# A transposed copy of the input, a first weight unit in four tiles, and a zero-one scatter matrix in a two-layer decoder trunk

**Trace summary.** One profiled execution on the slowest core, in us unless ns is written; L12 is line 12 of the kernel. 1 busy time (PEld: TensorE's weight loads), 2 busy tenths in 40 slices (PEclk: granted clock), 3 DMA queues, 4 the chain that ended last, 5 costly groups with the idle time before them and its releaser, 6 DMA issues.

```text
span 1633.9 us, 21702 instructions
## 1 busy us (share of the span) xinstructions
PE 1606.2 (98%) x7565; PEld 1331.2 (81%) x7565; DVE 1261.5 (77%) x1240; ACT 1063.4 (65%) x1114; POOL 35.1 (2%) x56
## 2 busy tenths in 40 slices
PE   8999999999999999999999999999999999999997
PEld 6888788887888877888888888888888888888885
DVE  5664765545655587888888888988888888898986
ACT  5566554444666655776776776776776776776775
POOL 0000000000000006000000000000000000000000
PEclk9999999999999998999999999999999999999999
DMA  9542455454543444998998998998998998998993
GB/s 349 181 148 110 154 186 202 180 187 159 195 181 129 147 168 182 374 372 311 378 371 314 369 372 314 371 372 314 369 378 310 373 371 329 355 371 333 354 372 118
DMA packets 65049, 454.38 MB, mean 278 GB/s; under 512 B 8384, under 2 KB 8640, under 8 KB 10096
## 3 DMA queue, kind: packets, MB, share of 16 engines
q1 hardware_dynamic: 64656, 452.57, 73.0%
q0 software_dynamic: 352, 1.25, 0.2%
HBM read 452.75 MB, written 1.05 MB: 278 GB/s over the span
## 4 chain that ended last, share of the span: by engine, by line
PE 95%; DVE 3%; ACT 1%; issue 1%; DMA 0%; DVEq 0%; SPq 0%; ACTq 0%
PE bank L426 29%; PE bank L428 29%; PE bank L427 29%; PE bank L635 2%; PE bank L506 1%; PE bank L528 1%; PE bank L743 1%; PE bank L742 1%; PE bank L456 1%; PE bank L516 1%; DVE gates L1233 0%; ACT w_hi L814 0%; PE bank L476 0%; PE bank L490 0%; DVE w_lo L1128 0%
## 5 line engine op out<-in xcount | busy, mean ns | idle before, releaser
L1128 DVE TENSOR_TENSOR w_lo<-raw_ring,w_hi 128x2048 fp32r<-128x2048 f32 x429 | 982.4, 2292 | 214.0 <-ACT w_hi L814 203.6
L814 ACT CAST w_hi<-raw_ring 128x2048 fp32r<-128x2048 f32 x429 | 819.4, 1912 | 132.8 <-PE bank L428 129.9
L426 PE MATMUL bank<-w_hi,xg_hi 128*128 128x512 f32 x896 | 360.4, 402 | 0.0
L428 PE MATMUL bank<-w_hi,xg_lo 128*128 128x512 f32 x896 | 351.1, 392 | 0.0
L427 PE MATMUL bank<-w_lo,xg_hi 128*128 128x512 f32 x896 | 349.7, 390 | 0.0
L426 PE MATMUL bank<-w_hi,t_hi 128*128 128x512 f32 x656 | 263.4, 402 | 3.2 <-DVE t_lo L1156 1.8
L428 PE MATMUL bank<-w_hi,t_lo 128*128 128x512 f32 x656 | 255.9, 390 | 0.0
L427 PE MATMUL bank<-w_lo,t_hi 128*128 128x512 f32 x656 | 255.6, 390 | 0.0
L426 PE MATMUL bank<-w_hi,aT_hi 128*128 128x512 f32 x536 | 210.2, 392 | 0.9 <-DVE aT_lo L1314 0.9
L428 PE MATMUL bank<-w_hi,aT_lo 128*128 128x512 f32 x536 | 208.9, 390 | 0.0
L427 PE MATMUL bank<-w_lo,aT_hi 128*128 128x512 f32 x536 | 208.6, 389 | 0.0
(11 more groups left out here) (168 smaller groups left out, 1018.3 us busy)
## 6 DMA issues: line engine op xcount, KB each, us to landing
raw_ring<-in_w_moe SPq DMA_DIRECT2D x336, 1024.0 KB, 4.8
raw_ring<-in_w_dense SPq DMA_DIRECT2D x93, 1024.0 KB, 4.8
xs<-in_x SPq DMA_DIRECT2D x2, 512.0 KB, 6.0
out<-work SPq DMA_DIRECT2D x4, 256.0 KB, 2.4
qT<-in_gain_ffn POOLq DMA_DIRECT2D x1, 512.0 KB, 5.7
qT<-in_gain_final POOLq DMA_DIRECT2D x1, 512.0 KB, 4.3
mask<-in_c_masks SPq DMA_DIRECT2D x1, 384.0 KB, 12.2
val<-in_c_route POOLq DMA_DIRECT2D x1, 200.0 KB, 5.4
```

Source lines behind the costliest of these rows:

```text
L426: pe.matmul(to, l_hi, r_hi, start=first, stop=False)
L428: return pe.matmul(to, l_lo, r_hi, start=False, stop=last)
L814: act.copy(w_hi[:, u % SPLIT, :], raw_ring[:, u % RAW, :]).then_inc(s_hi, 1)
L1128: dve.tensor_tensor(w_lo[:, s, :], raw_ring[:, u % RAW, :], w_hi[:, s, :].bitcast(F32), ALU.subtract).then_inc(s_lo, 1)
```

**Old kernel.**

| what | before |
|---|---|
| median of 3 runs (lowest to highest) | 1632.66 us (1632.24 to 1636.29) |
| the profiled execution, its own time | 1635.88 us |
| its span in the profile | 1633.9 us |
| TensorE matmul busy | 1606.2 us, 98% |
| VectorE busy | 1261.5 us, 77% |
| ScalarE busy | 1063.4 us, 65% |
| read from memory | 452.75 MB, 278 GB/s over the span |
| best of the page's 40 slices inside the experts, transfers | 378 GB/s |
| chain that ended last, by engine | TensorE 95%, VectorE 3%, ScalarE 1%, issue 1% |

**Reference program.**

```python
for layer in range(DEPTH):
    h = rms_norm(x, norm_mix[layer])
    proj = jnp.einsum('btd,dc->btc', h, w_in[layer])
    ...
    x = x + jnp.einsum('btd,de->bte', merged, w_out[layer])
    h = rms_norm(x, norm_ffn[layer])
    idx = layer // 2
    if layer % 2 == 0:
        x = x + swiglu(h, w_ff_gate[idx], w_ff_up[idx], w_ff_down[idx])
    else:
        x = x + moe_swiglu(h, w_router[idx], w_moe_gate[idx], w_moe_up[idx], w_moe_down[idx])
return rms_norm(x, norm_final)

def moe_swiglu(h, w_router, w_gate, w_up, w_down):
    logits = jnp.einsum('btd,de->bte', h, w_router, preferred_element_type=jnp.float32)
    top_val, top_idx = lax.top_k(logits, TOP_K)
    top_w = jax.nn.softmax(top_val, axis=-1)
    combine = jnp.sum(jax.nn.one_hot(top_idx, N_EXPERTS, dtype=jnp.float32)
                      * top_w[..., None], axis=-2).astype(h.dtype)
    out = jnp.zeros_like(h)
    for e in range(N_EXPERTS):
        out = out + combine[..., e:e + 1] * swiglu(h, w_gate[e], w_up[e], w_down[e])
    return out
```

**Change tried.** The host also lays out the input transposed (`x_T`), and it is loaded in two halves into a buffer of its own; ScalarE and VectorE split it from there, without TensorE's transposes. The first weight unit is loaded, rounded and multiplied in four tiles. The untransposed input and the identity come behind the second unit in the queue. 18 dummy passes run on a zeroed slice from the start in place of 12 behind the first transposes. In the expert layer the transposed `pick_w` is turned into a zero-one matrix (`is_gt`), its row sums become the weights of the slots (`slot_w`), and the outputs are scaled with these while they are rounded; the scatter has two passes in place of three.

The diff, cut to its core (declarations of semaphores and one argument list are left out):

```diff
@@ -63,7 +63,7 @@
 STEPS = [(b, 0, list(range(i, min(i + 4, HEADS[b])))) for b in "ABC" for i in range(0, HEADS[b], 4)]
 STEPS += [(b, 1, [i, i + 1]) for b in "ABC" for i in range(0, HEADS[b], 2)]
-WARM_START, WARM_HALF, WARM_CHOICE, WARM_RANK = 12, 6, 14, 5
+WARM_START, WARM_HALF, WARM_CHOICE, WARM_RANK = 18, 6, 14, 5
 FIRST_HALF_STEPS = 1 + max(k for k, (b, _, hs) in enumerate(STEPS) if O_AT[b] + hs[0] * DH < COL)
 LAG_PT, LAG_PV = 2, 3
 NSTEP = len(STEPS)
@@ -164,11 +164,13 @@
         sil = flat[:, 0:4 * FG].rearrange("p (n t c) -> p n t c", n=2, t=TB)
         act_tok = flat[:, 4 * FG:8 * FG].rearrange("p (n t c) -> p n t c", n=2, t=TB)
+        xT = flat[:, 0:KT * T].rearrange("p (k t) -> p k t", k=KT)
+
         xg_hi = sb("xg_hi", [P, KT, P], F32R)
         xg_lo = sb("xg_lo", [P, KT, P], F32R)
         pick = aT_hi[:, 1, FG:2 * FG].rearrange("p (t c) -> p t c", t=TB)
-        back_hi = sb("back_hi", [P, T], F32R)
-        back_lo = sb("back_lo", [P, T], F32R)
+        back = sb("back", [P, T], F32R)
+        slot_w = sb("slot_w", [P, 1])
         y_hi = aT_hi[:, :, :].rearrange("p n c -> p (n c)")
         y_lo = aT_lo[:, :, :].rearrange("p n c -> p (n c)")
         htok_hi = t_hi[:, :, :].rearrange("p k t -> p (k t)").rearrange("p (t c) -> p t c", t=TB)
@@ -321,9 +329,15 @@
                 a = slice(ch * COL, (ch + 1) * COL)
                 sp.dma_start(xs[:, :, a], x[0].rearrange("(t p) c -> p t c", p=P)[:, :, a]).then_inc(s_x[ch], 16)
-            load_x(0)
-            sp.dma_start(ident[:], c_ident).then_inc(s_ident, 16)
+            def load_xT(half):
+                to = slice(half * KT // 2, (half + 1) * KT // 2)
+                sp.dma_start(xT[:, to, :], x_T[:, to, :]).then_inc(s_xT[half], 16)
+
             sp.dma_start(gain_col[:], gains_T).then_inc(s_gain0, 16)
+            load_xT(0)
+            for k in range(4):
+                a = slice(k * COL, (k + 1) * COL)
+                sp.dma_start(raw_ring[:, 0, a], w_dense[0][:, a]).then_inc(s_tile[k] if k < 3 else s_raw[0], 16)
             def fill(u, turn_value, src):
@@ -340,9 +354,14 @@
                                      row(attn_sinks.rearrange("l h -> (l h)"), DEPTH * HEADS["A"])),
                                     (router[:], w_router[0].rearrange("(k p) e -> p k e", p=P))):
                         sp.dma_start(to, src).then_inc(s_const, 16)
-                fill(u, u - RAW + 1 if u >= RAW else None, w_dense[u])
+                if u:
+                    fill(u, u - RAW + 1 if u >= RAW else None, w_dense[u])
                 if u == 0:
+                    load_xT(1)
+                if u == 1:
+                    load_x(0)
                     load_x(1)
+                    sp.dma_start(ident[:], c_ident).then_inc(s_ident, 16)
             def item_stream(i, e):
@@ -435,9 +454,14 @@
             def square(u, kh, banks, between=None):
-                pe.wait_ge(s_lo, u + 1)
+                if u:
+                    pe.wait_ge(s_lo, u + 1)
                 for t, to in enumerate(banks):
                     for k in range(4):
+                        if u == 0 and t == 0:
+                            if k == 2:
+                                pe.wait_ge(s_trl, 2)
+                            pe.wait_ge(*((s_lo0, k + 1) if k < 3 else (s_lo, 1)))
                         if between:
                             between(t, k)
                         kt = 4 * kh + k
@@ -461,9 +485,7 @@
             def transpose_stream(n, half):
-                if n == 0:
-                    pe.wait_ge(s_x[half], 16)
-                elif n < 3:
+                if n < 3:
                     pe.wait_ge(s_xs, xs_before(n) - 2 + 2 * half)
                 else:
                     pe.wait_ge(s_xg, 2 * half + 2)
@@ -542,12 +565,9 @@
             def mixer(l):
                 u = unit0(l)
                 if l == 0:
-                    pe.wait_ge(s_ident, 16)
-                if l == 0:
-                    transpose_stream(0, 0)
-                pe.wait_ge(s_trl, 16 * l + 2)
-                if l == 0:
-                    keep_warm(WARM_START, bank[7], t_hi[:, 0:2, :].rearrange("p k t -> p (k t)"))
+                    pe.wait_ge(s_set, 2)
+                    keep_warm(WARM_START, bank[7], w_lo[:, SPLIT - 1, 0:COL]).then_inc(s_warm, 1)
+                pe.wait_ge(s_trl, 16 * l + 2 if l else 1)
                 for j in range(2 * IN_CG):
                     cg = j // 2
                     if j == 1:
@@ -556,8 +576,8 @@
                         pe.wait_ge(s_evac, 2 * IN_CG * l + 2 * (cg - 2) + 2)
                     def between(t, k):
-                        if (j, t, k) == (0, 0, 4):
-                            transpose_stream(2 * l, 1)
+                        if l and (j, t, k) == (0, 0, 4):
+                            transpose_stream(2, 1)
                         if j >= ATT_SLOT:
                             attention_part(l, 2 * (j - ATT_SLOT) + t, k)
                         if (j, t, k) == (2 * IN_CG - 1, 0, 4):
@@ -568,6 +588,8 @@
                     square(u + j, j % 2, [bank[(2 * cg + t) % 4] for t in range(TB)], between)
                     if j in QKT_SLOT:
+                        if l == 0:
+                            pe.wait_ge(s_ident, 16)
                         for b in range(*QKT_SLOT[j]):
                             qk_bank(l, b)
@@ -775,9 +797,9 @@
                 for ch in range(2):
                     pe.wait_ge(s_yl, i * 2 + (ch + 1))
                     for t in range(TB):
-                        product(bank[4 + 2 * ch + t][:], back_hi[:, t * P:(t + 1) * P], back_lo[:, t * P:(t + 1) * P],
-                                y_hi[:, ch * COL:(ch + 1) * COL], y_lo[:, ch * COL:(ch + 1) * COL],
-                                True, True).then_inc(s_cmb, 1)
+                        to, rows = bank[4 + 2 * ch + t][:], back[:, t * P:(t + 1) * P]
+                        pe.matmul(to, rows, y_hi[:, ch * COL:(ch + 1) * COL], start=True, stop=False)
+                        pe.matmul(to, rows, y_lo[:, ch * COL:(ch + 1) * COL], start=False, stop=True).then_inc(s_cmb, 1)
             head(0)
             with pe.Fori(0, N_EXP - 1) as i:
@@ -834,20 +860,28 @@
                 act.activation(std[:], var[:], ACT.Sqrt).then_inc(s_std, 1)
             def round_stream(n, half):
-                if n == 0 and half == 0:
-                    act.wait_ge(s_gain0, 16)
                 call = norm_call(n)
                 for b in (2 * half, 2 * half + 1):
-                    act.wait_ge(s_tr, 4 * call + b + 1)
+                    act.wait_ge(s_tr, 4 * call - 4 + b + 1)
                     for k in range(2):
                         kt = 2 * b + k
                         last = act.activation(t_hi[:, kt, :], tr_bank(call, b)[:, k * T:(k + 1) * T], ACT.Copy,
                                               scale=gain_col[:, n, kt:kt + 1])
                     last.then_inc(s_trh, 1)
+            def round_input(b):
+                for kt in (2 * b, 2 * b + 1):
+                    last = act.activation(t_hi[:, kt, :], xT[:, kt, :], ACT.Copy, scale=gain_col[:, 0, kt:kt + 1])
+                last.then_inc(s_trh, 1)
+
+            def first_tile(k):
+                act.wait_ge(s_tile[k] if k < 3 else s_raw[0], 16)
+                a = slice(k * COL, (k + 1) * COL)
+                act.copy(w_hi[:, 0, a], raw_ring[:, 0, a]).then_inc(s_hi0 if k < 3 else s_hi, 1)
+
             def round_transposed(call, half):
                 for b in (2 * half, 2 * half + 1):
-                    act.wait_ge(s_tr, 4 * call + b + 1)
+                    act.wait_ge(s_tr, 4 * call - 4 + b + 1)
                     act.copy(t_hi[:, 2 * b:2 * b + 2, :].rearrange("p k t -> p (k t)"), tr_bank(call, b)[:]).then_inc(s_trh, 1)
             def project_copy(l, cg, used):
@@ -995,10 +1029,19 @@
                     if k and down_too:
                         split_at(5)
-            round_stream(0, 0)
-            static(0)
+            act.wait_ge(s_set, 1)
+            fetch_set(ACT.Copy)
+            act.wait_ge(s_gain0, 16)
+            act.wait_ge(s_xT[0], 16)
+            round_input(0)
+            first_tile(0)
+            round_input(1)
+            for k in range(1, 4):
+                first_tile(k)
+            act.wait_ge(s_xT[1], 16)
+            round_input(2)
             static(1)
-            round_stream(0, 1)
+            round_input(3)
             static(2)
             mixer(0)
             act.wait_ge(s_const, 64)
@@ -1053,7 +1096,7 @@
             def middle(i):
                 turn(lambda j: split_at(i, 2 + j), 1, 1, 1, moe_unit(i, 2), ff0(i) + 1)
                 act.wait_ge(s_bk, i + 1)
-                act.copy(back_hi[:], bank[4][:, 0:T]).then_inc(s_bkh, 1)
+                act.activation(flat[:, 8 * FG:9 * FG], bank[4][:, 0:T], ACT.Copy, accum_out=slot_w[:]).then_inc(s_bkh, 1)
                 with act.Fori(0, EXPERT_G // 2 - 2) as pair:
                     for q in range(2):
                         v = 5 + 3 * q
```

(51 more changed lines are left out.)

**Effect.** About level: a run takes 0.28% less time than it did.

The changed kernel takes 1630.59 us, the median of 20 runs (1626.80 to 1632.93), against 1636.20 us of the kernel before, now over 20 runs too (1632.19 to 1636.97). The ratio is 0.9972, 95% interval 0.9964 to 0.9980: faster by 4.6 us (3.3 to 5.9), where 9.4 us had been forecast; the two medians stand 5.6 us apart. The three runs that the forecast started from had a median of 1632.66 us; over 20 runs the same kernel has 1636.20, because its runs lie in two groups, near 1632.4 and near 1636.5 us.

A forecast was written before the change was run, and what follows sets the result against it. TensorE, busy for all 890.00 us of the window shown, was taken as the limit in the experts, not the weight stream. 1632.66 - 6.9 (scatter) - 2.5 (start) = 1623.3 us, range 1620 to 1627.

The forecast's parts named there:

- an earlier start of the products: Opening: split unit 0 and transposed input start the first products near 7 us; with unit 1 earlier, 2.5 us net.
- The scatter: Experts: 28 passes in the loop at about 0.22 us give 6.2 us, the last expert's four 0.7: 6.9 us.
- The last expert's four passes: End of the experts: four scatter passes that overlap the additions behind them, perhaps 0.7 us saved.
- The clock: Opening: TensorE idles some 4 us between units 0 and 1; 0.9 us charged for the chance of slow passes.
- When the second unit starts: Opening: unit 1 starts at 17.5 us instead of 20.92, behind about as many transferred bytes: 3.4 us won.
- The landing: Opening: unit 1 landed at 13.43 us before; about as many bytes were expected ahead of it afterwards.
- the charge for the clock: Opening: 0.9 us charged against the 3.4 us won, for possible slow passes after TensorE idles.
- The base: Whole kernel: 1632.66 us, the time before the change from which 6.9 and 2.5 us were subtracted.
- The rival named with the forecast: Experts: weight stream sets the pace, saved passes become waits, start saves nothing, 1632 us; 0.06 given for within 0.3%.

**Why the prediction was wrong.**

The forecast was 1623.3 us, with at most 1627; measured were 1630.59 us. It said 9.4 us less (6.9 from a scatter with two passes in place of three, 2.5 from an earlier start of the products) and 4.6 came by the ratio, 5.6 by the medians. The main cause is in the experts: TensorE was taken for the only limit there, and of the 0.91 us of passes taken away per expert VectorE let only 0.50 arrive. The second is the clock, and the starting time of the sum was low as well.

**The scatter, forecast 6.9 us, measured 3.4 to 4.4. This is the main cause of the shortfall.** The step that failed: TensorE was busy for all of an expert's stretch, so each pass less would shorten it by its full 0.22 us, 6.2 us over the loop, and the scaling, moved into instructions that run anyway, would cost nothing. The passes did go, four per expert. But right behind the scatter TensorE needs the remainder of the activations from VectorE, which has the four additions of the scattered output in front of it. Before the change that remainder was ready 0.97 us before it was wanted, and TensorE saves 0.91 us, so next to nothing was left, less than the 0.13 us from the end of the remainder to the start of the pass that waited for it; the scaling that moved into the rounding made the chain 0.16 us longer, and the slack was gone. The distance between two experts fell from 124.80 to 124.30 us in place of 123.89. With the scatter changed alone it was 124.30 as well, with the four additions cut to an eighth 123.96, and with the scaling taken out 124.14. So of the 0.40 us given back per expert, 0.16 are the scaling, about another 0.18 VectorE's load ahead of the remainder, and 0.07 are open. Seven times 0.50 make 3.5 us in place of the 6.2 forecast for the loop. The last expert's four passes, forecast at 0.7 us, gave some 0.9 in the trace. Over the kernel the change of the scatter alone took off 3.3 us by the ratio (0.9980, interval 0.9970 to 0.9989) and 3.9 by the medians. The share of busy time could not show this: the slack of 0.97 us stood in the timeline, in the distance between VectorE's instruction and the pass that reads its output, and it was not looked up.

**The clock, forecast 0.9 us for a gap in the opening, measured about 2.3 over the whole kernel.** The step: TensorE would idle some 4 us between units 0 and 1, the first two 1 MB pieces of weights, and passes run slow behind it would cost 0.9 us. This term was too small. It idled 3.67 us. In the profiled execution the granted clock then fell to one half, 1.2 in place of 2.4 GHz, over some 3.3 us, and unit 1 took 7.16 us in place of 5.44. Over all runs the changed kernel spent 19.1 us at half clock and the kernel before 14.4; at 0.5 us per us that is 2.3 us, with a standard error of 0.5. The new opening alone shows the same: 3.7 us better than before at equal clock, 1.1 us in the mean. With 15 dummy passes in the gap the time at half clock fell to 13.5 us and the mean time from 1630.5 to 1628.1 us, while the time at equal clock stayed (1620.9 and 1621.4). The Trainium skill, page "TensorE: Matmul & The Clock Gate", section "What's actually happening", has a gate that is closed to half rate by default and released by activity, in a window that runs free of the kernel, so that the number of slow passes differs from run to run. The traces agree that the number differs: behind gaps of 3.4 to 3.7 us the same opening had 0, 3.3, 3.3 and 6.9 us at half clock. Not all of the 4.7 us more need lie in the opening. At the router, the stretch from 600 to 640 us, the profiled execution of before had 10.4 us at half clock and that of after 13.6. With the new opening alone the profiled execution had none behind the gap and 13.6 at the router. No run separates whether the new opening has a part in that, so how the 2.3 us divide between the gap and the router stays open.

**When the second unit starts, forecast 17.5 us, measured 18.50.** The landing came out to 0.01 us (13.42 for 13.43), but that is luck: over six profiled kernels with this opening it lay between 12.41 and 13.42. Overlooked was a wait: unit 1 reads the last quarter of the input as well, and its remainder stands behind unit 1's own on VectorE (17.57 to 18.44 us). With that quarter moved ahead, unit 1 started 4.38 us behind its landing in place of 5.08, so the wait costs 0.70 us. The early landings of other executions hide it: the start was 17.74 with the new opening alone. At equal clock that opening was worth 3.7 us against the 3.4 forecast before the charge for the clock, and 3.05 in its trace, so the size of this term was about right, with an overlooked wait in it.

**The base.** The forecast subtracted from 1632.66 us, a median of three runs. The kernel before has two groups of runs, near 1632.4 us (clock 0.997 or 0.998) and near 1636.5 (0.994 to 0.996), and most lie in the upper. Against the 1636.20 us of 20 runs the same sum would have given 1626.8 us. This step explains no part of the ratio, but 3.5 of the 7.3 us between forecast and measured time.

The rival named with the forecast, that the stream of weights holds the pace of an expert, did not happen: the distance moved by 0.34 us when only VectorE's additions were cut, with no wait for a weight unit in their place, and the transfers in the stretch of the experts went from 353 to 355 GB/s.

**What to carry to other kernels.**

Before work is taken off an engine that reads 98% busy, look in the timeline for every other engine's result that it consumes soon behind that place, and write down how early each is ready: a saving arrives whole only while it stays clearly under the smallest of these distances, less whatever the change adds to that engine. An early start is worth what the second piece of work can follow up on; where a gap opens behind it, the clock can take back much of the gain (1.72 of 2.42 us in the profiled execution), and a few dummy passes are cheap: fifteen held the next unit back by some 0.3 us. And compare medians only where the granted clocks agree: here one version's runs differ by 4 us from the clock alone.

**What the runs showed of the hardware.**

- Each us at half clock cost 0.50 us, over the 20 runs of the changed kernel: 14.4 and 19.1 us of it are 7.2 and 9.6 us of kernel time.
- No gain in clock was seen when a gap of 3.67 us was shortened to 2.86: mean granted clock 0.9942 and 0.9941, over 20 and 7 runs.
- The landing of the second 1 MB unit moved by 1.0 us between executions with the same queue of transfers (12.41 to 13.42 us), while its products started 5.08 us behind it in the two timelines compared.
- A scale that is read per partition made ScalarE's rounding of 128x512 longer by 0.10 us (two took 1.27 us, against 1.07 without it). The Trainium skill, page "ScalarE: Activation LUTs", section "What ACT_TABLE_LOAD costs", puts such an operand at about 93 ns; the trace agrees. VectorE's form with the scale took 1.41 us for two, against 1.29.
- TensorE's idle column showed nothing at the place where 0.31 us were lost per expert; the distances between starts (0.44 and 0.33 us in place of 0.23) show them.
